# Rounding the weights of 28 chunks by casting DMA instead of ScalarE and VectorE, and joining GpSimd's adds over a pair of blocks

## What was changed

All 28 chunks A and B of blocks 2 to 15 become split chunks whose two parts are made by DMA. A casting DMA issued by GpSimd (float32 in HBM to float32r in SBUF) writes the high part; ScalarE negates it into the low part's buffer; an accumulating DMA issued by GpSimd adds the weights. These chunks are no longer loaded raw; B of blocks 0 and 1 is full, A of blocks 0 and 1 is made as before. Seven B chunks (even blocks 2 to 14) so pass from full to split. GpSimd issues 56 such DMAs where it issued 14. From pair 1 on, its sums take both blocks of a pair in one instruction (1024 instead of 512 columns, and 2 x 256 instead of 256 for the last). The buffers are cut anew: raw weights 10 to 5, high parts 5 to 8, low parts 5 to 7, products 4 of one block to 3 of a pair, squares 4 to 3; ScalarE and VectorE prepare chunks 5 steps ahead instead of 6, casts are issued 8 ahead.

```diff
-LOOK = 6
+LOOK = 5
-RAW, SPLIT, PROD, PACC, SQ, UBANKS = 10, 5, 4, 6, 4, 4
-LO_BY_DMA_FROM = 2
-SPLIT_B = (3, 5, 7, 9, 11, 13, 15)
+RAW, HI, LO, PROD, PACC, SQ, UBANKS = 5, 8, 7, 3, 6, 3, 4
+BY_BLOCK = (0,)
+LOOK_CAST = 8
+CASTS_FIRST = 9
+DMA_SEMS = 8
...
+def way_of(i):
+    if i >= N_IN:
+        return LO_BY_DVE
     kind, blk = ORDER[i]
-    return kind == PART_G or kind == PART_B and blk not in SPLIT_B
+    if kind == PART_G:
+        return FULL_W
+    if kind == PART_A:
+        return LO_BY_DVE if blk < 2 else HI_BY_CAST
+    if blk < 2:
+        return FULL_W
+    return HI_BY_CAST
...
 def adds_of(p):
-    if p == 0:
+    if p in BY_BLOCK:
         return [(j, s) for s in range(2) for j in range(1, ADDS[p] + 1)]
-    return [(j, s) for j in range(1, ADDS[p] + 1) for s in range(2)]
+    return [(j, 1) for j in range(1, ADDS[p] + 1)]
...
             def make_hi(i):
                 if FULL[i]:
                     return
+                if WAY[i] == HI_BY_CAST:
+                    act.wait_ge(hi_cast[nth_cast(i) % DMA_SEMS], 16 * (nth_cast(i) // DMA_SEMS + 1))
+                    wait_slot_free(act, i, LO)
+                    nc.scalar.activation(w_lo_at(i, 0, D), w_hi_at(i, 0, D).bitcast(f32), ACT.Copy, scale=-1.0)\
+                      .then_inc(neg_set, 1)
+                    return
...
+            def cast_hi(i):
+                if WAY[i] != HI_BY_CAST:
+                    return
+                wait_slot_free(pool, i, HI)
+                pool.dma_start(w_hi_at(i, 0, D), source(i)).then_inc(hi_cast[nth_cast(i) % DMA_SEMS], 16)
+
             def add_lo(i):
                 if FULL[i] or lo_on_dve(i):
                     return
-                pool.wait_ge(neg_set, nth_lo(i) + 1)
-                slot = nth_split(i) % SPLIT
-                pool.dma_start(part(w_lo, slot, D), source(i), accum_op=ALU.add).then_inc(lo_added[slot], 16)
+                pool.wait_ge(neg_set, nth_neg(i) + 1)
+                pool.dma_start(w_lo_at(i, 0, D), source(i), accum_op=ALU.add)\
+                    .then_inc(lo_added[nth_neg(i) % DMA_SEMS], 16)
...
             def add_products(lo, hi):
                 for n in range(lo, hi):
                     p, j, side = ADD_ORDER[n]
-                    total = part(pacc, (2 * p + side) % PACC, 2 * TOK)
+                    first = side if p in BY_BLOCK else 0
+                    at = ((2 * p + first) % PACC) * 2 * TOK
+                    total = pacc[:, at:at + (side - first + 1) * 2 * TOK]
                     if j < ADDS[p]:
                         pool.wait_ge(prod_ready, 2 * COUPLE_AT[p, j, side] + 2)
                         if j > 1:
                             pool.wait_ge(pool_added, adds_through(p, j - 1, side))
-                        fill = FILL_AT[p, j, side]
-                        nc.gpsimd.tensor_tensor(total, total, part(prod, fill % PROD, 2 * TOK), ALU.add)\
+                        at = (2 * (FILL_AT[p, j, side] % PROD) + first) * 2 * TOK
+                        nc.gpsimd.tensor_tensor(total, total, prod[:, at:at + (side - first + 1) * 2 * TOK], ALU.add)\
                           .then_inc(pool_added, 1)
...
+            for i in range(CASTS_FIRST):
+                cast_hi(i)
+            for i in range(LOOK):
+                add_lo(i)
             for i in range(N_IN):
+                if CASTS_FIRST <= i + LOOK_CAST < N_IN:
+                    cast_hi(i + LOOK_CAST)
+                add_products(adds_ready(ACT_UNTIL[i - 1]) if i else 0, adds_ready(ACT_UNTIL[i]))
                 if i + LOOK < N_IN:
                     add_lo(i + LOOK)
-                add_products(adds_ready(ACT_UNTIL[i - 1]) if i else 0, adds_ready(ACT_UNTIL[i]))
```

More of the change, by code:

```diff
@@ L43 @@
 ACT_STEP, DVE_STEP = 3.7, 3.7
-LOOK = 6
+LOOK = 5
 HEAD_SPLITS = 3
-RAW, SPLIT, PROD, PACC, SQ, UBANKS = 10, 5, 4, 6, 4, 4
-LO_BY_DMA_FROM = 2
-SPLIT_B = (3, 5, 7, 9, 11, 13, 15)
+RAW, HI, LO, PROD, PACC, SQ, UBANKS = 5, 8, 7, 3, 6, 3, 4
+BY_BLOCK = (0,)
+FULL_W, LO_BY_DVE, LO_BY_NEG, HI_BY_CAST = "full", "lo_by_dve", "lo_by_neg", "hi_by_cast"
+LOOK_CAST = 8
+CASTS_FIRST = 9
+DMA_SEMS = 8
 LATE = 3
@@ L78, with nth, nth_raw, nth_hi @@
 AT = {chunk: i for i, chunk in enumerate(ORDER)}
-def is_full(i):
+def way_of(i):
     if i >= N_IN:
-        return False
+        return LO_BY_DVE
     kind, blk = ORDER[i]
-    return kind == PART_G or kind == PART_B and blk not in SPLIT_B
-FULL = [is_full(i) for i in range(N_ALL)]
+    if kind == PART_G:
[5 more added lines that the diff above has]
+    return HI_BY_CAST
+WAY = [way_of(i) for i in range(N_ALL)]
+FULL = [way == FULL_W for way in WAY]
 RAW_GATES = 1 + sum(GATES_AFTER_PAIR[:PAIRS - 1])
+def nth(ways, i):
+    return sum(way in ways for way in WAY[:i])
 def nth_split(i):
-    return i - sum(FULL[:i])
+    return nth((LO_BY_DVE, LO_BY_NEG, HI_BY_CAST), i)
+def nth_raw(i):
+    return nth((FULL_W, LO_BY_DVE, LO_BY_NEG), i)
+def nth_hi(i):
+    return nth((LO_BY_DVE, LO_BY_NEG), i)
+def nth_dve_lo(i):
+    return nth((LO_BY_DVE,), i)
+def nth_neg(i):
+    return nth((LO_BY_NEG, HI_BY_CAST), i)
+def nth_cast(i):
+    return nth((HI_BY_CAST,), i)
 SPLIT_CHUNKS = [i for i in range(N_ALL) if not FULL[i]]
+RAW_CHUNKS = [i for i in range(N_ALL) if WAY[i] != HI_BY_CAST]
 def lo_on_dve(i):
[L101 to L112, removed]
+    return WAY[i] == LO_BY_DVE
 LAST_SPLIT_IN = max(i for i in SPLIT_CHUNKS if i < N_IN)
@@ L147, in adds_of, with add_side @@
 def adds_of(p):
-    if p == 0:
+    if p in BY_BLOCK:
         return [(j, s) for s in range(2) for j in range(1, ADDS[p] + 1)]
-    return [(j, s) for j in range(1, ADDS[p] + 1) for s in range(2)]
+    return [(j, 1) for j in range(1, ADDS[p] + 1)]
+def add_side(p, s):
+    return s if p in BY_BLOCK else 1
 COUPLES = [(p, j, s) for p in range(PAIRS) for j, s in couples_of(p)]
@@ L157 @@
 ADD_AT = {add: n for n, add in enumerate(ADD_ORDER)}
-FILLS = [(p, j, s) for p, j, s in COUPLES if j]
-FILL_AT = {couple: n for n, couple in enumerate(FILLS)}
+FILLS = [(p, j, s) for p, j, s in ADD_ORDER if j < ADDS[p]]
+FILL_AT = {fill: n for n, fill in enumerate(FILLS)}
 def conv_order():
@@ L203, in act_ready @@
     p, _, s = COUPLES[n // 2]
-    return AT[PART_A, 2 * p + (s if p == 0 else 1)] + (1 if p in (0, PAIRS - 1) else 2)
+    return AT[PART_A, 2 * p + add_side(p, s)] + (1 if p in (0, PAIRS - 1) else 2)
 ACT_UNTIL = paced(2 * len(COUPLES), ACT_STEP, act_ready,
-                  lambda i: 0.95 * (not FULL[i + LOOK]) * (1 if lo_on_dve(i + LOOK) else 2) + 0.28 * (ORDER[i][0] != PART_A), 0.41)
+                  lambda i: 0.95 * {FULL_W: 0, LO_BY_NEG: 2}.get(WAY[i + LOOK], 1) + 0.28 * (ORDER[i][0] != PART_A), 0.41)
 def adds_ready(products):
@@ L272, in conv_block_kernel @@
         w_raw = place("w_raw", RAW * D, f32)
-        w_hi = place("w_hi", SPLIT * D, f32r)
-        w_lo = place("w_lo", SPLIT * D, f32r)
+        w_hi = place("w_hi", HI * D, f32r)
+        w_lo = place("w_lo", LO * D, f32r)
         v_at = used[0]
@@ L278, in conv_block_kernel @@
         prod_at = used[0]
-        prod = place("prod", PROD * 2 * TOK, f32)
+        prod = place("prod", PROD * 4 * TOK, f32)
         pacc = place("pacc", PACC * 2 * TOK, f32)
@@ L326, in hk, with w_hi_at, w_lo_at, raw_slot @@
             return t[:, k * T + lo:(k + 1) * T]
-        def stationary(t, i, k):
-            at = (nth_split(i) % SPLIT) * D + k * P
-            return t[:, at:at + P]
+        def w_hi_at(i, at, size):
+            at += (nth_split(i) % HI) * D
+            return w_hi[:, at:at + size]
+        def w_lo_at(i, at, size):
+            at += (nth_split(i) % LO) * D
+            return w_lo[:, at:at + size]
+        def raw_slot(i):
+            return part(w_raw, nth_raw(i) % RAW, D)
         def tap(c, k):
@@ L368, in conv_block_kernel @@
         hi_set, neg_set, lo_set, mm_done = sem("hi_set"), sem("neg_set"), sem("lo_set"), sem("mm_done")
-        lo_added = [sem(f"lo_added{n}") for n in range(SPLIT)]
+        lo_added = [sem(f"lo_added{n}") for n in range(DMA_SEMS)]
+        hi_cast = [sem(f"hi_cast{n}") for n in range(DMA_SEMS)]
         sig_ready, v_ready, gate_ready, raw_silu = sem("sig_ready"), sem("v_ready"), sem("gate_ready"), sem("raw_silu")
@@ L383, in wait_loaded @@
         def wait_loaded(eng, i):
-            eng.wait_ge(w_in_sem[i % RAW], 16 * (i // RAW + 1))
+            n = nth_raw(i)
+            eng.wait_ge(w_in_sem[n % RAW], 16 * (n // RAW + 1))
         def wait_lo(eng, i):
             if lo_on_dve(i):
-                eng.wait_ge(lo_set, nth_lo(i) + 1)
+                eng.wait_ge(lo_set, nth_dve_lo(i) + 1)
             else:
-                eng.wait_ge(lo_added[nth_split(i) % SPLIT], 16 * lo_slot_use(i))
+                eng.wait_ge(lo_added[nth_neg(i) % DMA_SEMS], 16 * (nth_neg(i) // DMA_SEMS + 1))
         def wait_used(eng, i):
@@ L401, in wait_drained, with wait_slot_free @@
             eng.wait_ge({PART_A: v_ready, PART_B: sig_ready, PART_G: gate_ready}[kind], blk + 1)
-        def free_split_slot(eng, i):
```

(70 more changed lines are left out.)

## What the kernel has to compute

```python
def conformer_conv_mixer(h, w_in, w_dw, b_dw, ln_g, ln_b, w_out):
    u = h @ w_in                                  # 1024 x 6144
    a, b, gate = jnp.split(u, 3, axis=-1)
    v = a * jax.nn.sigmoid(b)
    v = causal_dwconv(v, w_dw) + b_dw             # 31 taps
    v = layernorm(v, ln_g, ln_b)
    return (jax.nn.silu(v) * jax.nn.silu(gate)) @ w_out
...
x = x + conformer_conv_mixer(rmsnorm(x, norm_g), ...)
return rmsnorm(x, final_g)
```

## Where the time went without the edit

| | |
|---|---|
| Median of 3 runs | 256.32 us (255.81 to 257.69) |
| Profiled execution | 256.53 us, span of its slowest core 254.6 us |
| TensorE busy | 244.7 us, 96% |
| VectorE busy | 200.9 us, 79% |
| ScalarE busy | 187.8 us, 74% |
| GpSimd busy | 152.6 us, 60% |
| DMA, HBM read | 44.00 MB, 177 GB/s over the span |
| Software queue (GpSimd) | 7.34 MB, 15.7% of 16 engines |
| Hardware queue | 37.71 MB, 46.3% of 16 engines |

### Profiler output for the unedited kernel

One profiled execution on the slowest core, in us unless ns is written; L12 is line 12 of the kernel. 1 busy time (PEld: TensorE's weight loads), 2 busy tenths in 40 slices (PEclk: granted clock), 3 DMA queues, 4 the chain that ended last, 5 costly groups with the idle time before them and its releaser, 6 DMA issues.

```text
span 254.6 us, 3811 instructions; the slowest of 8 cores (252.4 to 254.6 us)
## 1 busy us (share of the span) xinstructions
PE 244.7 (96%) x1230; PEld 216.3 (85%) x1230; DVE 200.9 (79%) x433; ACT 187.8 (74%) x366; POOL 152.6 (60%) x142
## 2 busy tenths in 40 slices
PE   7799999999999999999999999999999999999990
PEld 7688889979989989988988988988888888888770
DVE  0457367999854996998998999999996879986543
ACT  3348999258979998988988988799828576766221
POOL 1611289925996998998998999999961000000000
PEclk9978888888888888888888888888899999999997
DMA  6999985968933962983982983804253459910022
GB/s 136 301 334 335 274 257 140 281 167 212 248 82 97 303 161 78 289 203 82 292 194 80 272 223 91 322 5 157 93 165 84 165 183 244 351 50 0 3 79 86
DMA packets 13268, 45.30 MB, mean 178 GB/s; under 512 B 1600, under 2 KB 1856, under 8 KB 13248
## 3 DMA queue, kind: packets, MB, share of 16 engines
q1 hardware_dynamic: 11232, 37.71, 46.3%
q0 software_dynamic: 2016, 7.34, 15.7%
HBM read 44.00 MB, written 1.05 MB: 177 GB/s over the span
## 4 chain that ended last, share of the span: by engine, by line
PE 89%; issue 3%; DMA 3%; DVE 2%; ACT 1%; SPq 0%; DVEq 0%; POOLq 0%; POOL 0%; ACTq 0%
PE u L910 42%; PE u L918 32%; PE u L970 13%; DMA x_sb<-xT_dram 3%; PE col_ps L872 1%; ACT w_hi L477 0%; PE bc_ps L926 0%; DVE x_sq L688 0%; PE bc_ps L941 0%; PE bc_ps L945 0%; SPq L449 0%; DVE rows L803 0%; ACT u L600 0%; DVE y_lo L769 0%; DVE rows L794 0%
## 5 line engine op out<-in xcount | busy, mean ns | idle before, releaser
L836 POOL TENSOR_TENSOR pacc<-pacc,prod 128x512 f32<-128x512 f32 x96 | 124.1, 1469 | 10.9 <-ACT prod L522 9.6
L675 DVE SCALAR_TENSOR_TENSOR acc<-v,wdw,acc 128x256 f32<-128x256 f32 x256 | 103.6, 480 | 0.0
L910 PE MATMUL u<-h,w_raw 128*128 128x256 f32 (+1 forms) x384 | 102.8, 434 | 0.0
L910 PEld LDWEIGHTS u<-h,w_raw 128*128 128x128 f32 x384 | 81.6, 214 | 17.0
L522 ACT ACTIVATE prod<-v,wdw 128x256 f32<-128x256 f32 x192 | 82.0, 499 | 5.6 <-POOL pacc L836 5.5
L918 PE MATMUL u<-h_hi,w_hi 128*128 128x286 f32 x184 | 60.8, 331 | 0.0
L918 PE MATMUL u<-h_lo,w_hi 128*128 128x286 f32 x184 | 58.3, 317 | 0.0
L918 PE MATMUL u<-h_hi,w_lo 128*128 128x286 f32 x184 | 58.3, 317 | 0.0
L610 DVE TENSOR_TENSOR w_lo<-w_raw,w_hi 128x1024 fp32r<-128x1024 f32 x25 | 34.2, 1379 | 20.4 <-ACT w_hi L477 20.4
L477 ACT ACTIVATE w_hi<-w_raw 128x1024 fp32r<-128x1024 f32 x39 | 40.6, 1049 | 8.8 <-DMA w_raw<-w_in_dram 6.7
L918 PEld LDWEIGHTS u<-h_lo,w_hi 128*128 128x128 f32 x184 | 40.2, 218 | 0.7
(11 more groups left out here) (80 smaller groups left out, 201.2 us busy)
## 6 DMA issues: line engine op xcount, KB each, us to landing
w_raw<-w_in_dram SPq DMA_DIRECT2D x48, 512.0 KB, 8.5
w_raw<-w_out_dram SPq DMA_DIRECT2D x16, 512.0 KB, 4.4
w_lo<-w_in_dram POOLq DMA_DIRECT2D x14, 512.0 KB, 9.3
x_sb<-xT_dram SPq DMA_DIRECT2D x4, 288.0 KB, 5.8
rows<-x_rows_dram SPq DMA_DIRECT2D x2, 512.0 KB, 10.9
out_dram<-rows SPq DMA_DIRECT2D x4, 256.0 KB, 2.0
fin_g<-final_g_dram SPq DMA_DIRECT2D x1, 512.0 KB, 10.0
wdw<-w_dw_dram SPq DMA_DIRECT2D x1, 248.0 KB, 8.6
```

What stands on the lines that cost most here:

```text
L675: nc.vector.scalar_tensor_tensor(out=a, in0=tap(c, k), scalar=weight(c, k), in1=a, op0=ALU.mult, op1=ALU.add)\
L836: nc.gpsimd.tensor_tensor(total, total, part(prod, fill % PROD, 2 * TOK), ALU.add)\
L910: last = nc.tensor.matmul(to, w_raw[:, at:at + P], hk(h if i else xg, k, lo), start=k == 0, stop=k == KD - 1)
```

## Measured

The kernel now needs 9.9% more time.

The changed kernel takes 282.19 us (median of 6 runs, 281.79 to 283.57) against 257.17 us for the kernel before in the same sessions: a ratio of 1.0989, 95% interval 1.0952 to 1.1026.

What follows compares the result with a forecast made beforehand. The later of TensorE and GpSimd sets the end. GpSimd's 29 to 37 us of issues, less 6 to 15 from joined adds and some 11 of waiting, gave 3 to 20 us later; about 9 was taken: 265 us, range 250 to 279.

Steps and rivals of the forecast that it cites:

- the bound in the middle: Up to the LayerNorm sums: the later of TensorE and GpSimd sets the end; after the change GpSimd, with TensorE starving.
- 42 more issues at 0.7 us, joined sums that give little back: GpSimd's stream: 42 more DMA issues cost 29 to 37 us; joined sums return 6 us over seven pairs, up to 15.
- Its last add comes 3 to 20 us later; I take 9: GpSimd's last add before the LayerNorm sums: net 3 to 20 us later, taken as about 9 us for the kernel.
- what follows the LayerNorm sums would take as long as before: Stage from the LayerNorm sums to the end: no change in its time was forecast, and no term given.
- TensorE gains 6 to 8 us: TensorE's gate matmuls: seven B chunks, split instead of full, save about 0.9 to 1.2 us each, 6 to 8 us.
- the strongest rival: GpSimd keeps pace through far cheaper 1024-column adds and hidden issues; TensorE's 7 us come through: 249.5 us; faster by over 1%: 0.28.

## Afterwards

### Why the prediction was wrong

The prediction said 265 us, 250 to 279, slower; the kernel takes 282.19 against 257.17 us. The direction and the bound in the middle were right. The size was not.

**The main cause of the measured outcome is GpSimd's stream of instructions.** It carries the convolution's sums and the issue of every casting and accumulating DMA in one order, and it became longer than TensorE's work. With the sums cut to 64 columns and all 56 DMAs kept, the changed kernel took 260.15 us where the kernel before took 256.11: all but 4 of the 25 us went. (In that run the output projection was also at the upper clock, which is worth some of it.) With the sums whole and the DMAs behind the first eight split chunks cut to an eighth of their columns, it took 277 to 280 us at the same 21.66 us per pair of blocks. By the marks of the profiles 13.8 of the 25 us arise up to the last LayerNorm sums, where this stream and the weights that wait in it set the pace; the other 11.2 lie behind them and are told below.

**"42 more issues at 0.7 us, joined sums that give little back": the issues were right, the joined sums gave nothing.** The forecast terms, 15.3 us of sums and eight issues at 0.7, make 20.9 us per pair; it measured 21.65. The 1024-column sum was estimated at 2.35 us and takes 2.5 from start to start, twice the 1.23 to 1.24 of a 512-column sum. So a pair's sums still take 16.2 us (from 186.01 to 202.19 us, where no DMA is issued) as they did before (16.1), and not 15.3. What is left of 21.65, 5.4 us for eight issues, is 0.68 each. The Trainium skill, GPSIMD Engine Reference, sections Specifications and Elementwise — side-by-side cycle accounting, gives a clock of 1.2 GHz and about 2.6 cycles per element for a two-input sum; by these figures a column would take 2.2 ns, an estimate. The trace is a little above it, 2.4 ns per column for 512 and for 1024 columns alike. Adding the 42 issues alone to the kernel before gave 21.30 us per pair against 19.45.

**"Its last add comes 3 to 20 us later; I take 9": the term was mis-sized.** The last final sum started 14.7 us later (202.19 against 187.48). Only 6.9 us of that come from the pace of the middle. The other 7.8 us are there when pair 1 ends (84.18 against 76.42), and the prediction's sum had no term for them: a casting DMA, ScalarE's negation, an accumulating DMA and then the matmuls form a chain through GpSimd's stream, and a cast landed 8.5 to 13.5 us after its issue while the DMA engines were over 90% busy. With 42 small extra issues and no weights on that path, pair 1 ended at 77.33 us. With short sums it ended at 75.99 us even with all the casts and the new numbers of buffers, so neither casts nor issues nor buffers make the delay alone; it appeared only with casts on the path and whole sums in front of them. The change also moved the issue of the accumulating DMA behind the sums of its step. That this order matters was not tried.

**The step that failed outright: that what follows the LayerNorm sums would take as long as before.** The prediction put no term there. The stage took 74.5 us instead of 63.3. TensorE was busy in it for 67.3 instead of 56.5 us with the same matmuls, at a granted clock of 0.81 instead of 1.00 in the output projection: 10.8 of the 11.2 us. Two other kernels confirm the price. In one that changed only the sums' joining, two cores of one run needed 63.4 us at 1.00 and 73.4 at 0.81 for this stage. In one that split the seven B chunks without DMA, with the LayerNorm sums as late as in the changed kernel (205 to 207 us), six cores needed 64.4 to 65.0 us at 1.00 and two needed 73.2 and 73.4 at 0.81. So it is the clock and not the later start. At the upper clock the changed kernel's stage would probably not be back at 63.3 us either: with small DMAs it took 67.6 to 69.7 us on the cores with a mean of 0.99 or 1.00. Output weights have only five raw buffers instead of ten there, and ScalarE waits for them (7.7 us in four waits in the changed kernel). That these buffers are the reason was not tried.

**"TensorE gains 6 to 8 us": the size was right, and it was lost.** With GpSimd's sums cut short, TensorE set the pace again and took 18.28 instead of 19.46 us per pair at the same clock of 0.81: 1.18 us for each B chunk that is split instead of full, where 0.9 to 1.2 was forecast. In the changed kernel GpSimd's 21.65 us per pair hide it. Even with the short sums the LayerNorm sums started only 1.8 us earlier than before, after TensorE had waited 4.6 us for accumulating DMAs, and the kernel took 260.15 us, so the strongest rival, 249.5 us with those 6 to 8 us coming through, was never near. Splitting the same seven B chunks in the kernel before, with ScalarE and VectorE making the parts, doesn't bring the gain either: it took 280.65 us, as slow as the changed kernel. VectorE's subtraction, 1.22 us undisturbed, took up to 8.45 us beside GpSimd's adds, and TensorE waited for VectorE.

**What stays open.** Why the granted clock falls where it does. In the kernel before, all eight cores were at 0.81 from 80 to 170 us and back at 1.00 for the output projection. In other executions of it some cores had a mean of 0.97 and took 245 us where their neighbours had 0.87 and took 254. In the changed kernel some cores ran the first 80 to 100 us at 0.94 to 1.00, with TensorE pausing, and then stayed near 0.81 to the end; others had about 0.81 in both stages. A TensorE that is held up does not always meet the lower clock at the end: the variant with small DMAs, as much held up, had 0.96 to 1.00 there. In the runs with short sums, with small DMAs and with split B chunks, cores 0 and 1, 2 and 3, 4 and 5, 6 and 7 had nearly the same clock by twos in the middle, and the twos of one die (cores 0 to 3, 4 to 7) could differ. So these 10.8 us are not shown to follow from the change in every execution.

### What to carry to other kernels

When DMAs that must be issued by GpSimd replace work of other engines, cost them in GpSimd's own order: here 0.5 to 0.7 us each, in a stream that was already busy for 85.3 of the 90 us from 80 to 170 us. Before counting on joined instructions, look whether their cost has a fixed part: here two sums of 512 columns and one of 1024 both took 2.5 us. A second, longer delay hides in how late an issue enters that stream, because its data still need 8.5 to 13.5 us and another engine's pass before they are of use. And where the stage behind the bottleneck ran at the upper clock, it may run at the lower one after the change; put a price on it (here one stage took 63 us at 1.00 and 73 at 0.81) before narrowing the range.

### What the runs showed of the hardware that was not expected

- A VectorE subtraction with both inputs in SBUF, 1.22 us undisturbed, was stretched to 5.48 and 8.45 us and ended only about when a row of GpSimd adds ended, while taps with one input in PSUM kept 480 ns.
- The cores of one run can meet the clock's lower stretch at different times: core 5 at 0.81 then 1.00, core 2 at 0.99 then 0.81, in one execution of one program. The second was 7 us ahead at the LayerNorm sums and 3 us behind at the end.
- A GpSimd sum of 1024 columns took 2.5 us from start to start, two of 512 columns 2.46 to 2.47: nothing is saved by joining them.
- At a granted clock of 0.81 one stage of the same matmuls kept TensorE busy for 67 us, at 1.00 for 56.5 to 58.
- Cutting 20 MB from the software queue's traffic left the pace of the changed kernel's middle as it was: 21.66 against 21.65 us per pair.
